# Hybrid attention and expert layer: the head's conditioning tiles, its VectorE sums and the order of its output products

### What is the reference?

```python
mod = silu(c) @ w_ada + b_ada                   # [1, 6*1024]; the same with c_ctx for the context rows
sh1, sc1, g1, sh2, sc2, g2 = split(mod, 6)
hn = rms_norm(x, norm1_w) * (1 + sc1) + sh1     # x [256, 1024]; hn_ctx from ctx [256, 1024]
pq, pk, pv, pr, paf, pab, p_b, p_c, p_x = split(hn @ w_in, ...)
# GLA: forget gates from (paf, pab) @ low-rank up, decayed chunk states of 64 tokens, both directions,
# context tokens give the first states; per-head rms_norm, times silu(pr)
y_conv = p_b * conv3(p_c * p_x)
h = x + g1 * (concat([y_gla, y_conv]) @ w_out)  # w_out [1024, 1024]
hn2 = rms_norm(h, norm2_w) * (1 + sc2) + sh2
top4, idx = top_k(hn2 @ router_w + router_b, 4) # of 32 experts
act = swiglu_clamped(hn2[tok] @ w_gu[e] + b_gu[e])   # w_gu [32, 1024, 2048]
h = h + g2 * sum(weight * (act @ w_dn[e] + b_dn[e])) # w_dn [32, 1024, 1024]
out = rms_norm(h, final_norm_w)
```

### Which lines change?

- Loads: the first 2048 modulation columns come as four ordinary tiles of 512 columns over all of K (`HEAD_LOADS`), in the order 2, 0, then 3, 1, with the q/k tile between the pairs. Each load names what frees its slot: a PSUM job, or the count `ada_part` of VectorE's partial sums. Expert 0's tiles stand in the same list, the two `w_out` tiles among them.
- Conditioning: each tile is its own product with outputs of 128 columns in four column groups. Modulation, the low-rank product and the q and k products are done in two halves of K; the second conditioning pair stands between them.
- `ada_partial` writes its sum to the tensor that holds the result later (g1_bc, mod, g2h, scaled), not to the slot; `ada_sum` reads it there. Several `ada_sum` stand later in TensorE's order; `ada_partial(11)` and the adds of tiles 10 and 11 are placed anew on VectorE.
- The constants of the low-rank gates and the biases are issued on GpSimd once the last conditioning tile is through.
- Output product: the four conv row blocks of all four products come first, then the transposes of the GLA rows, then the four GLA row blocks. `flip_tokens(0)` and `logits(0)` follow all products, and on VectorE `route(0)` follows the second token half's residual and norm.

```diff
@@ -48,12 +48,16 @@
...
-HEAD_TILES = ([("adak", j, j, "adaP") for j in range(4)] + [("in", Q0, 4, "qk3"), ("in", V0, 5, "v3")]
-              + [("ada", NT * a, a - 4, f"ada{a}") for a in range(4, 8)]
-              + [("in", R0, 0, "r1"), ("in", C0, 1, "c1"), ("ada", NT * 8, 4, "ada8"), ("in", X0, 2, "x1"),
-                 ("in", B0, 3, "b1"), ("ada", NT * 9, 5, "ada9"), ("ada", NT * 10, 4, "ada10"),
-                 ("ada", NT * 11, 5, "ada11"), ("out", 0, 4, "wo01"), ("out", NT, 5, "wo11")])
-TILE_NO = {(what, col): t for t, (what, col, slot, job) in enumerate(HEAD_TILES)}
+HEAD_LOADS = [("ada", NT * 2, 0, "adaP2"), ("ada", 0, 1, "adaP0"), ("in", Q0, 4, "qk3"),
+              ("ada", NT * 3, 2, "adaP3"), ("ada", NT, 3, "adaP1"), ("in", V0, 5, "v3"),
+              ("ada", NT * 4, 0, KC * 1), ("ada", NT * 5, 1, KC * 2), ("ada", NT * 6, 2, KC * 3),
+              ("ada", NT * 7, 3, KC * 4), ("ada", NT * 8, 0, KC * 5), ("in", R0, 4, "r1"),
+              ("ada", NT * 9, 1, KC * 6), ("in", C0, 2, "c1"), ("in", X0, 3, "x1"), ("in", B0, 5, "b1"),
+              ("ada", NT * 10, 0, KC * 7), ("ada", NT * 11, 1, KC * 8), ("expert", 0, 0, None),
+              ("expert", 1, 1, None), ("out", 0, 4, "wo01"), ("expert", 2, 2, None), ("expert", 3, 3, None),
+              ("out", NT, 5, "wo11"), ("expert", 4, 4, None), ("expert", 5, 5, None)]
+HEAD_TILES = [load for load in HEAD_LOADS if load[0] != "expert"]
+TILE_NO = {(what, col): t for t, (what, col, slot, free) in enumerate(HEAD_TILES)}
...
@@ -94,33 +93,34 @@
...
             job(f"xT{g}{half}", (2, 3, 4, 5))
-    job("adaP", (0,))
-    job("modT", (1,))
-    job("aa", (7,))
...
+    job("adaP2", (0,))
+    job("adaP0", (1,))
+    job("modT0", (7,))
+    job("aa", (2,))
     for g in range(4):
-        job(f"z{g}", (2, 3))
-    job("qk1", (4, 5, 6))
+        job(f"qk{g}", (3 + g,))
+    job("adaP3", (0,))
+    job("adaP1", (1,))
+    job("modT1", (7,))
+    for g in range(4):
+        job(f"z{g}", (7, 2))
+    job("v0", (4, 5, 6))
     job("ada4", (1, 0))
-    job("qk2", (4, 5, 6))
-    job("qk3", (4, 5, 6))
-    job("v0", (4, 5, 6))
+    job("v1", (4, 5, 6))
     job("ada5", (1, 0))
-    job("v1", (4, 5, 6))
-    job("ada6", (1, 0))
     job("v2", (4, 5, 6))
     job("v3", (4, 5, 6))
-    job("ada7", (1, 0))
-    job("ada8", (1, 0))
+    job("ada6", (1, 0))
     for g in range(4):
         job(f"kp{g}", (2, 3))
     job("dec", (7,))
     for t in range(2):
         job(f"bT{t}", (2, 3))
+    job("ada7", (1, 0))
+    job("ada8", (1, 0))
     for t in range(2):
         job(f"r{t}", (4, 5, 6))
     job("ada9", (1, 0))
-    job("ada10", (1, 0))
     for t in range(2):
...
             s = 2 * "cxb".index(what) + half
             job(f"kvf{s}", (2, 7))
             job(f"kvb{s}", (3, 6))
-        if what == "c":
-            job("ada11", (1, 0))
+        if what != "b":
+            job("ada10" if what == "c" else "ada11", (1, 0))
 
     job("kvf6", (2, 7))
...
         job(f"oo{t}", (3, 6))
+    job("wo00", (0,))
+    job("wo10", (1,))
+    job("wo01", (4,))
+    job("wo11", (5,))
     for t in range(2):
         job(f"yT{t}", (2, 3))
-    job("wo00", (4, 5, 6))
-    job("wo10", (4, 5, 6))
-    job("wo01", (4, 5, 6))
     for half in range(2):
         job(f"h2T0{half}", (2, 3))
     job("logits0", (7,))
-    job("wo11", (4, 5, 6))
-    job("bias", (0,))
+    job("bias", (6,))
     for half in range(2):
         job(f"h2T1{half}", (2, 3))
-    job("logits1", (1,))
+    job("logits1", (7,))
     job("rank", (2,))
     job("turn", (2,))
...
@@ -423,19 +423,21 @@
...
-            for t, (what, col, j, job) in enumerate(HEAD_TILES):
-                if head_nth(t):
-                    after_job(sp, last_job_before(t, j))
-                if what == "adak":
-                    sp.dma_start(ring_gu[:, j], w_ada[0].rearrange("(t c p) n -> p t c n", p=P, c=GU_K)
-                                 [:, col, :, 0:4 * NT]).then_inc(landed[j], 16)
+            holder = {}
+            for what, col, j, free in HEAD_LOADS:
+                if j in holder:
+                    before = holder[j]
+                    if isinstance(before, int):
+                        sp.wait_ge(ada_part, before)
+                    else:
+                        after_job(sp, before)
+                holder[j] = free
+                if what == "expert":
+                    load_expert_tile(col, 0)
                 else:
                     sp.dma_start(ring[:, j], source[what].rearrange("(k p) n -> p k n", p=P)[:, :, col:col + NT])\
                         .then_inc(landed[j], 16)
 
-            for j in range(SLOTS):
-                after_job(sp, last_job_before(len(HEAD_TILES), j))
-                load_expert_tile(j, 0)
             sp.wait_ge(tab_ready, 1)
             with sp.Fori(1, E) as e:
...
@@ -508,6 +499,17 @@
...
+            after_job(pool, "adaP1")
+            for q in range(4):
...
+            pool.dma_start(a_bias[:, 0:QK], a_bias_f[0].partition_broadcast(P)).then_inc(l_abias, 16)
+            pool.dma_start(a_bias[:, QK:2 * QK], a_bias_b[0].partition_broadcast(P)).then_inc(l_abias, 16)
+            for t in (4, 5):
+                pool.dma_start(ada_bias[:, t % 2, :], b_ada[0, t * NT:(t + 1) * NT].partition_broadcast(P))\
+                    .then_inc(l_bias[t % 2], 16)
+            pool.dma_start(norm_bc[:, :], norm2_w[0].partition_broadcast(P)).then_inc(l_norm, 16)
...
@@ -770,34 +774,29 @@
...
-            dve.wait_ge(mod_step, 3)
-            after_read(dve, "modT")
-            dve.tensor_tensor(scale_c[:, :, :], scale_c[:, :, :],
-                              cols0[:, 64:72].unsqueeze(2).broadcast_to([P, KC, 2]), ALU.mult).then_inc(mod_ready, 1)
-            dve.wait_ge(mod_ready, 1)
-            for g in (0, 1):
-                for half in range(2):
+            for half in range(2):
+                ks = slice(4 * half, 4 * half + 4)
+                ps = await_job(dve, f"modT{half}")
+                scales, shifts = (ps[:, n * P:(n + 1) * P].rearrange("p (k u) -> p k u", k=4)[:, :, 0:2] for n in range(2))
+                dve.scalar_tensor_tensor(out=scale_c[:, ks, :], in0=scales, scalar=1.0,
+                                         in1=cols0[:, 24 + 4 * half:28 + 4 * half].unsqueeze(2).broadcast_to([P, 4, 2]),
+                                         op0=ALU.add, op1=ALU.add).then_inc(mod_step, 1)
+                was_read(dve.tensor_tensor(shift_c[:, ks, :], shifts,
...
+                dve.wait_ge(mod_step, half + 1)
+                after_read(dve, f"modT{half}")
+                dve.tensor_tensor(scale_c[:, ks, :], scale_c[:, ks, :],
+                                  cols0[:, 64 + 4 * half:68 + 4 * half].unsqueeze(2).broadcast_to([P, 4, 2]), ALU.mult)\
+                    .then_inc(mod_ready, 1)
+                dve.wait_ge(mod_ready, half + 1)
+                for g in (0, 1):
                     after_read(dve, f"xT{g}{half}")
-            for k in range(KC):
-                dve.tensor_scalar(hnT[:, 0, k, :], hnT[:, 0, k, :], scale_c[:, k, 0:1], shift_c[:, k, 0:1],
-                                  ALU.mult, ALU.add).then_inc(hn_x, 1)
+                for k in range(4 * half, 4 * half + 4):
+                    dve.tensor_scalar(hnT[:, 0, k, :], hnT[:, 0, k, :], scale_c[:, k, 0:1], shift_c[:, k, 0:1],
+                                      ALU.mult, ALU.add).then_inc(hn_x, 1)
 
...
@@ -820,17 +819,19 @@
...
 
+            partial = {4: g1_bc[:, 0:NT], 5: g1_bc[:, NT:2 * NT], 6: mod[:, 1, 0:NT], 7: mod[:, 1, NT:2 * NT],
+                       8: mod[:, 0, 0:NT], 9: mod[:, 0, NT:2 * NT], 10: g2h[:, :], 11: scaled[:, :]}
+
             def ada_partial(a):
 
                 t = TILE_NO["ada", NT * a]
                 dve.wait_ge(landed[head_slot(t)], 16 * (head_nth(t) + 1))
-                tile = ring[:, head_slot(t)]
-                dve.tensor_scalar(tile[:, 0, :], tile[:, 0, :], c_st[:, 0, 0:1], None, ALU.mult)\
-                    .then_inc(ada_part, 1)
+                tile, dst = ring[:, head_slot(t)], partial[a]
+                dve.tensor_scalar(dst, tile[:, 0, :], c_st[:, 0, 0:1], None, ALU.mult).then_inc(ada_part, 1)
                 for k in range(1, KC):
                     dve.wait_ge(ada_part, KC * (a - 4) + k)
-                    dve.scalar_tensor_tensor(out=tile[:, 0, :], in0=tile[:, k, :], scalar=c_st[:, k, 0:1],
-                                             in1=tile[:, 0, :], op0=ALU.mult, op1=ALU.add).then_inc(ada_part, 1)
+                    dve.scalar_tensor_tensor(out=dst, in0=tile[:, k, :], scalar=c_st[:, k, 0:1],
+                                             in1=dst, op0=ALU.mult, op1=ALU.add).then_inc(ada_part, 1)
 
             ada_partial(4)
...
@@ -923,16 +924,8 @@
...
             dve.memset(scores[:, :, :, :, :], 0.0).then_inc(sc_zero, 1)
+            ada_partial(11)
             ada_scale(9, mod[:, 0, NT:2 * NT], slice(NT, 2 * NT))
-            for half in range(2):
...
@@ -941,6 +934,13 @@
...
```

(233 more changed lines are left out.)

20 lines of the change are left out of this document (6 added, 14 removed).

### What did one profiled run look like?

How to read it: one execution, slowest core, us unless ns; L and a number is a source line. 1 busy time by engine, 2 the same in 40 slices (tenths; PEclk the granted TensorE clock), 3 DMA queues, 4 the chain that set the end, 5 groups by cost and what they waited for, 6 DMA issues and landing times.

```text
span 1230.7 us, 17222 instructions
## 1 busy us (share of the span) xinstructions
PE 1108.5 (90%) x6593; PEld 502.5 (41%) x6594; DVE 313.0 (25%) x767; ACT 158.4 (13%) x342; POOL 31.0 (3%) x69
## 2 busy tenths in 40 slices
PE   4799869789999999989999999999999999999996
PEld 3255548454434334433333333334343433333332
DVE  1356444353111112222111121111222112111112
ACT  3122000140000001110000000001111000000002
POOL 5001000110000000000000000000000000000000
PEclk9799879899999999999999999999999999999999
DMA  9959645046999999999999978999999999999995
GB/s 331 390 200 323 220 155 196 18 155 254 428 428 429 428 429 429 429 429 428 429 428 429 429 313 351 430 429 429 429 428 429 428 429 430 428 428 429 429 428 226
DMA packets 48289, 452.31 MB, mean 368 GB/s; under 512 B 4072, under 2 KB 4288, under 8 KB 22640
## 3 DMA queue, kind: packets, MB, share of 16 engines
q1 hardware_dynamic: 46528, 447.76, 87.3%
q0 software_dynamic: 1632, 4.28, 1.2%
q10 hardware_dynamic: 112, 0.04, 0.0%
HBM read 451.01 MB, written 1.05 MB: 367 GB/s over the span
## 4 chain that ended last, share of the span: by engine, by line
PE 52%; DMA 36%; DVE 8%; issue 2%; ACT 1%; SPq 0%; DVEq 0%; ACTq 0%
DMA ring_gu<-in_w_gu_dram 31%; PE bank L1560 25%; PE bank L1586 10%; PE bank L1376 4%; PE bank L1545 3%; DMA ring_gu<-in_w_ada_dram 3%; PE bank L1441 2%; PE bank L1226 2%; DMA ring<-in_w_ada_dram 2%; DVE ring L832 2%; DVE gu_b L1161 2%; PE bank L1575 1%; DVE gu_c L1168 1%; DVE act_st L1178 1%; PE bank L1616 1%
## 5 line engine op out<-in xcount | busy, mean ns | idle before, releaser
L1560 PE MATMUL bank<-ring_gu,xs 128*64 128x512 f32 x2112 | 479.3, 598 | 18.2 <-DMA ring_gu<-in_w_gu_dram 17.5
L1560 PEld LDWEIGHTS bank<-ring_gu,xs 128*64 128x64 f32 x2112 | 148.0, 137 | 309.9 <-issue 258.0
L1586 PE MATMUL bank<-ring_dn,act_st 128*64 128x512 f32 x1056 | 233.9, 594 | 40.4 <-DVE act_st L1178 40.4
L1586 PEld LDWEIGHTS bank<-ring_dn,act_st 128*64 128x64 f32 x1056 | 87.4, 137 | 161.8 <-issue 161.8
L1145 DVE TENSOR_SCALAR pick<-slot_no,item_pos 128x128 bf16<-128x128 f32 x66 | 18.7, 284 | 412.7 <-PE bank L1616 412.7
L560 ACT ACTIVATE put<-bank 128x256 f32<-128x256 f32 x33 | 12.7, 384 | 681.7 <-PE bank L1616 681.7
L1153 DVE SCALAR_TENSOR_TENSOR y_tok<-bank,slot_w,g2h 128x512 f32<-128x512 f32 x33 | 24.8, 750 | 213.9 <-PE bank L1586 213.9
L1161 DVE TENSOR_TENSOR gu_b<-bank,bias_e 128x512 f32<-128x512 f32 x66 | 45.4, 687 | 119.3 <-PE bank L1575 119.3
L1545 PE MATMUL bank<-y_tok,put 64*128 64x512 f32 x264 | 65.6, 615 | 0.9 <-DVE y_tok L1153 0.9
L1226 PE MATMUL bank<-ring,hnT 128*128 128x512 f32 (+1 forms) x160 | 63.7, 555 | 0.0
L1536 PE MATMUL bank<-pick,hn_parts 128*128 128x64 bf16 x1632 | 53.2, 193 | 0.8 <-DVE pick L1100 0.8
(11 more groups left out here) (263 smaller groups left out, 543.7 us busy)
## 6 DMA issues: line engine op xcount, KB each, us to landing
ring_gu<-in_w_gu_dram SPq DMA_DIRECT2D x128, 2048.0 KB, 21.8
ring_dn<-in_w_dn_dram SPq DMA_DIRECT2D x64, 2048.0 KB, 20.8
ring<-in_w_ada_dram SPq DMA_DIRECT2D x8, 2048.0 KB, 16.5
ring<-in_w_in_dram SPq DMA_DIRECT2D x6, 2048.0 KB, 11.2
ring_gu<-in_w_ada_dram SPq DMA_DIRECT2D x4, 2048.0 KB, 26.2
ring<-in_w_out_dram SPq DMA_DIRECT2D x2, 2048.0 KB, 7.7
ada_bias<-in_b_ada_dram POOLq DMA_DIRECT2D x8, 256.0 KB, 6.4
h<-in_x_dram SPq DMA_DIRECT2D x2, 512.0 KB, 3.8
```

What stands on the lines that cost most here:

```text
L1560: ins = pe.matmul(gu_ps[n][h * TOK:(h + 1) * TOK, :], xs[:, GU_K * j + c, :], cols.rearrange("p (a b) -> p a b", b=8)[:, :, 4 * h:4 * h + ...
L1586: ins = pe.matmul(dn_ps[h * TOK:(h + 1) * TOK, :], act_st[:, DN_K * n + c % 2 * 2 + c // 2, :], ring_dn[:, n, c, h * NT:(h + 1) * NT], sta ...
```

### What were the times without the change?

| | before |
|---|---|
| time, median of 3 (us) | 1232.54 |
| the profiled execution's time (us) | 1232.43 |
| its span (us) | 1230.7 |
| TensorE busy in the span (us, share) | 1108.5 (90%) |
| VectorE busy (us) | 313.0 |
| ScalarE busy (us) | 158.4 |
| moved by DMA (MB, mean GB/s) | 452.31, 368 |
| mean granted TensorE clock (share of full) | 0.976 |

### Did it help?

Change in run time: -3.4%.

The changed kernel takes 1190.47 us (median of 4 runs, 1188.78 to 1191.75), the kernel before 1232.1 us in the same comparison. The ratio is 0.966, 95% interval 0.9641 to 0.9678: 41.6 us faster.

A forecast was written before the change was run, and what follows sets the result against it. The prediction took the weight stream to bound the expert part and TensorE the head. Terms -17 (sums), -6 and +2 (output, routing), 0 (start) and -3 (clock) sum to -24, giving 1208 us, range 1196 to 1220.

The forecast's parts named there:

- One for one: From first expert item to end: weight stream sets the pace, so each us the first gather starts earlier comes off the total.
- The start, priced at zero: First 42 us of the head: about 11 us of q and k moved in, against +8 and about 3, net 0.
- +8: Conditioning product at the start: from 64 instructions, 15 us, to 256 shorter ones, 23 us.
- +3: Start of the head: a second modulation round adds about 3 us.
- -11 for q and k: Start of the head: first halves of q and k, about 11 us, put where TensorE is busy 21.36 of 42 us.
- The sums, -17: Head: TensorE's four waits for VectorE's modulation sums, 17.1 us, all removed by freeing slots at VectorE and moving sums later.
- -3: Head: less idling lifts the granted clock (0.84 in the first 42 us) a little, 3 us faster.
- The output order, -6 and +2: End of head: conv half fills the 6.2 us wait for GLA rows, -6; first token half's routing loses cover, +2.
- The forecast of the slower side: Head: 256 conditioning instructions near 0.2 us each take 50 us, gates come late, waits return; about 1238 us, chance 0.04 slower.

### Why was the prediction right in kind and too small?

**The main cause.** The kernel is 41.6 us faster because TensorE reaches the first expert item 44.7 us earlier (229.98 and 274.69 us). Behind that point nothing was changed, the DMA engines are full (share 1.01 at 429 GB/s), and the length is 956 and 957 us in the two profiled executions. In the head TensorE's idle time fell from 54.2 to 19.7 us and its busy time by 10.2 us, the latter at a higher granted clock (0.98 in place of 0.90 as the mean of the head). With each part put alone into the kernel before, the start gained 15.1 us, the slots and sums 24.1 us and the output order 4.8 us. Together that is 44.0 us, and the whole change gains 43.8 us against the same 1234.3 us of the kernel before. So no sign is seen of one part hiding another's gain, though the intervals of the first two reach more than 5 us to either side.

**One for one: right.** The prediction said that a us won before the first gather comes off the total. The gather moved by 44.7 us and the span by 43.7. From the gather to the end it was 956.0 to 957.9 us in all six kernels that were run.

**The start, priced at zero: the step that failed.** The prediction set +8 us for the conditioning product and +3 for a second modulation round against 11 us of q and k moved forward, net zero. Put alone into the kernel before, the start gained 15.1 us. The +8 rested on reading the mean duration of a weight load, 0.089 us, as the pace of the instructions: 256 of them were to take 23 us. They took 7.6 us in the chain (3.75 us for the first 128, then 1.89 and 2.00 for 64 each), 0.030 us apiece, because weight loads and matmuls for the four column groups overlap: a single one lasts 0.110 us (load) and 0.273 us (matmul) in the trace. The Trainium skill, "TensorE: Matmul & The Clock Gate", section "LDWEIGHTS (loading the stationary operand)", puts a load at its columns divided by 1.2 in ns; an estimate for 32 columns by it is 27 ns. The pace seen here at full clock, 29 to 31 ns, is near that; the duration that the trace gives a single load, 110 ns, and the pace at half clock, 59 ns, are not.

The other half of that mistake was the price of the old form. The prediction took its 3.67 us for 16 instructions as a fixed cost, 15 us for the four tiles. But there the granted clock was low, as these windows of the kernel before show (after the window's length, TensorE's busy us; the last three numbers are granted clock, DMA share and GB/s):

```profile
24.00:30.00 6.00, 2.77 (x20) 0.42 (x16) 0.00 (x0) 0.00 (x0) 0.00 (x0) 0.80 1.02 378
30.00:36.00 6.00, 3.08 (x16) 0.59 (x16) 0.00 (x0) 0.00 (x0) 0.00 (x0) 0.50 1.00 401
```

The durations of its single matmuls (shortest, median, longest, in ns):

```profile
L1259 PE MATMUL bank<-ring_gu,c_st x64: 592/1009/1062, 22.3 to 40.5; 128*32 128x512 f32 x64
```

TensorE was busy half the time, waiting for tiles, and from 30 to 36 us it ran at 1.2 GHz. The four tiles kept it busy for 1.92, 2.50, 3.64 and 3.53 us, 11.6 us in all: the first, still at a granted clock of 1.00, took no longer than a tile in the new form. The changed kernel with q and k taken out of these waits fell to 0.50 as well and paid 3.77 us for the last tile. With them in place it stayed at 1.00 and paid 1.89 or 2.00, the same columns in half the time. So the price follows the clock and not the form. The Trainium skill, "TensorE: Matmul & The Clock Gate", section "HAM oscillation — how this bites in real kernels", describes the same pattern, waits for DMA between short groups of matmuls that throttle the clock again, and the trace agrees: 0.50 with the waits, 1.00 without.

From the first conditioning instruction to the first value product it is 56.8 us before (22.34 to 79.13) and 41.7 us after (21.69 to 63.41), 15.1 us less. By the two traces:

| piece | before | after |
|---|---|---|
| waits for conditioning tiles | 7.5 | 0 |
| conditioning product | 11.6 | 7.6 |
| modulation and low-rank product | 7.4 | 9.2 |
| q and k | 21.5 | 21.2 |
| gate product, with its wait of 3.0 us before | 7.9 | 3.7 |
| first modulation sum | 0.9 | 0 (later) |

So the -11 for q and k was too large (they could only fill 7.5 us of waits), the +8 came out at -4, the +3 at +2, and the gate product, -4, was not in the sum at all: it no longer stands behind VectorE's first modulation sum. When the filling alone was taken out of the changed kernel, the kernel became 3.3 to 7.3 us slower, by which of the times is used; the other pieces were not run apart.

**The sums, -17: the waits as forecast, short by the clock.** The prediction had TensorE's four waits for the modulation sums, 17.1 us, go entirely. They did, and the kernel before with only its slots freed at VectorE and its sums moved later gained 24.1 us. The difference is in part the clock: after its longest wait TensorE worked at a granted clock of 0.50, and without the waits the same matmuls up to the gather took 5.1 us less. The prediction knew of the clock but gave the whole head -3 for it, where busy time fell by 10.2 us (4.0 of it in the conditioning product). Of the two causes that it gave for the waits, tiles that land late and sums that stand early in TensorE's order, the second weighed more: in the longest wait, 11.5 of the 17.1 us, VectorE began the sum without waiting for its tile.

**The output order, -6 and +2: right sum, both terms too small.** The prediction had -6 for filling the wait for the GLA rows and +2 for routing without cover. Alone the new order gained 4.8 us. The product itself ended 12.5 us sooner: 6.2 of wait, 2.6 of flips and logits moved out, the rest reads and half-clock work behind the wait. The stretch from it to the gather grew by 7.8 us, 2.6 of them the flips and logits that moved in. That stretch grew also because both token halves are now normed and routed behind the last product: in the changed kernel TensorE is idle for 4.1 of its 21.0 us at a mean granted clock of 0.76, in the kernel before for 2.7 of 14.1 us at 0.88.

**The forecast of the slower side** needed short instructions at 0.2 us each; they took 0.030.

### What carries over to other kernels?

In a stage that waits for data, move ready work of a later stage into the waits: it pays twice, once by the idle time that it fills and once by the clock at which the waiting stage itself then runs (0.50 and 1.00 here). Before pricing instructions from rows of such a stage, read the granted clock beside them, and take the pace from a chain piece with its count (3.75 us for 128), not from the mean duration of one, which overlaps with its neighbours. For a wait on another engine, look at what that engine was doing before it began: if it waited for a transfer, free the buffer earlier, at the engine that reads it last; if it was busy with other work, move the product that waits. Both were done at once here, so their shares are not known.

### What did the runs show of the hardware that was not expected?

- Matmuls with 32 weight columns and 128 moving columns in f32, in four column groups in turn, go by at 29 to 31 ns per matmul with its load at full clock (1.89 to 2.00 us for 64), though a weight load of this shape is shown with 110 ns and a matmul with 273 ns. At half clock it is 59 ns (3.77 us for 64).
- 512 moving columns or four times 128 cost the same per column. At a granted clock of 1.00, 16 matmuls of 512 took 1.92 us (first tile of the kernel before) and 64 of 128 took 1.89 us (after). At half clock it was 3.76 us with the slots and sums alone (0.51 from 37.69 to 41.45 us) and 3.77 us without the filling (0.50).
- Rows of 512 columns (2 KB in DRAM) came in within 1% as fast as rows of 2048 (8 KB): from 24 to 36 us, 386 GB/s with a DMA share of 1.05 after the change, and 389 GB/s with 1.01 before it.
